# Attention in pairs of heads: scores on both row halves, values on both column halves, four slots, no loop

### Which function is being tuned?

```python
def gqa_attend(q, k, v):                       # grid attention: 8 query heads, 2 key/value heads of 64
    s = jnp.einsum('bmkgd,bskd->bkgms', q, k).astype(jnp.float32) * (HEAD_DIM ** -0.5)
    p = jax.nn.softmax(s, axis=-1).astype(v.dtype)
    return jnp.einsum('bkgms,bskd->bmkgd', p, v)
...
    # neighbourhood attention: 4 heads, a bias on the latent scores, all context keys
    s_w = jnp.einsum('bqhd,bqwhd->bhqw', q_r, k_w).astype(jnp.float32) * scale + bias_r
    s_c = jnp.einsum('bqhd,bchd->bhqc', q_r, k_c).astype(jnp.float32) * scale
    p = jax.nn.softmax(jnp.concatenate([s_w, s_c], axis=-1), axis=-1).astype(v_l.dtype)
...
    y_l = jnp.concatenate([oa_l, ob[:, n_ctx:], on_l], axis=-1) @ w_out[i]
    if need_ctx:                               # only in the first layer
        y_c = jnp.concatenate([oa_c, ob[:, :n_ctx], on_c], axis=-1) @ w_out[i]
```

### What does the change do?

Items are worked in pairs `p` (items 2p and 2p+1), whose heads lie on rows 0 to 63 and 64 to 127. The grid heads are reordered so that a pair shares a query block and has one key/value head each; `w_out`'s rows are reordered on the host to match. The score matmuls of the two items alternate, one on each row half, and so do their value matmuls, one on each column half. The exponentials and transposed copies have four slots, the local scores go into the exponentials' slots, and the loop is gone: all tiles are straight code. A pair's scores wait until both items of the pair before are exponentiated.

```diff
-                pe.wait_ge(staged_lo, i * 2 * TURN + 2)
-                scores(0)
-                scores(1)
-                for m in range(items):
-                    turns(m)
-                    if m >= 1:
-                        values(m - 1)
...
-                    if m + 2 < items:
-                        scores(m + 2)
-                values(items - 1)
+            def scores(p):
+                if p:
+                    pe.wait_ge(exped, 2 * p)
+                if p % (N_ITEM // 2) == 0:
+                    pe.wait_ge(staged_lo, 2 * (2 * p // N_ITEM) + 2)
+                u = 2 * p // N_ITEM % 2
+                for c in range(0, keys, 512):
+                    cols = slice(c, min(c + 512, keys))
+                    for n, (qs, ks) in enumerate(((b.q_hi, b.k_hi), (b.q_lo, b.k_hi), (b.q_hi, b.k_lo))):
+                        for m in (2 * p, 2 * p + 1):
+                            q, kblk, _ = head(m)
+                            mm = pe.matmul(b.sc_ps[:, m % 2, cols], qs[halves[m % 2], u, q, :], ks[halves[m % 2], kblk, cols],
                                            start=(n == 0), stop=(n == 2))
+                mm.then_inc(scored, 1)
...
+            def values(p):
+                k = p // 2
+                pe.wait_ge(copied_a, 2 * p + 2)
+                pe.wait_ge(copied_b, 2 * p + 2)
+                if p % 2 == 0 and k >= 2:
+                    pe.wait_ge(normed, k - 1)
+                for kt in range(key_tiles):
+                    for m in (2 * p, 2 * p + 1):
+                        pe.matmul(b.o_ps[halves[m % 2], k % 2, p % 2, :], head(m)[2](kt), b.pT[:, m % 4, kt, :],
                                   start=(kt == 0), stop=(kt == key_tiles - 1))
 
+                pe.wait_ge(inverted, p + 1)
+                for m in (2 * p, 2 * p + 1):
+                    mm = pe.matmul(b.o_ps[halves[m % 2], k % 2, 2 + p % 2, :], b.inv[:, m:m + 1].to_broadcast([P, HD]), g.ident,
                                    start=True, stop=True)
...
+            scores(0)
+            for p in range(pairs):
+                if p + 1 < pairs:
+                    scores(p + 1)
+                turns(2 * p)
+                turns(2 * p + 1)
+                if p:
+                    values(p - 1)
+            values(pairs - 1)
...
+            for p in range(pairs):
+                more = p + 1 < pairs
+                copy(2 * p)
+                if p >= 3 and p % 2:
+                    keep_rows((p - 3) // 2)
+                if more:
+                    exp(2 * p + 2)
+                copy(2 * p + 1)
+                if more:
+                    exp(2 * p + 3)
...
+            for p in range(pairs):
+                more = p + 1 < pairs
+                if more:
+                    maximum(2 * p + 2)
+                copy(2 * p)
+                if more:
+                    maximum(2 * p + 3)
+                copy(2 * p + 1)
+                dve.wait_ge(exped, 2 * p + 2)
+                dve.reciprocal(b.inv[:, 2 * p:2 * p + 2], b.total[:, 2 * p:2 * p + 2]).then_inc(inverted, 1)
+                if p >= 3 and p % 2:
+                    normalise((p - 3) // 2)
...
-        b.e = a.sb("at_e", [P, 2, T])
-        b.s = a.sb("at_s", [P, 2, T])
-        b.pT = a.sb("at_pT", [P, 2, NT, P])
+        b.e = a.sb("at_e", [P, 4, T])
+        b.pT = a.sb("at_pT", [P, 4, NT, P])
...
-        b.inv_rows = a.sb("at_inv_rows", [HD, 2, 4, P])
+        b.inv_rows = a.sb("at_inv_rows", [P, 2, 2, P])
...
+    paired = paired[:, [0, 4, 1, 5, 2, 6, 3, 7] + list(range(A_HEADS, D // HD))].reshape(DEPTH, D, D)
```

More of the change, by code:

```diff
@@ L637, in attend @@
 def attend(nc, g, b, block, name, tiles, first, key_tiles, local_bias, when):
-    TURN = 2
-    items, groups = TURN * N_ITEM, TURN * N_ITEM // 4
+    pairs, groups = tiles * N_ITEM // 2, tiles * N_ITEM // 4
     keys = key_tiles * P
@@ L656, in attend @@
     inverted, valued, rows_kept, normed = (g.sem(f"{name}_{n}") for n in ("inverted", "valued", "rows_kept", "normed"))
+    halves = [slice(0, HD), slice(HD, P)]
     def is_local(m):
@@ L661, in head @@
     def head(m):
-        n = m % N_ITEM
+        n, part = m % N_ITEM, m % 2
         if n < A_HEADS:
-            v = n // A_GROUP
-            return n % A_GROUP, v * HD, 0, lambda kt: g.qkv[:, kt, A_W + A_KVW + v * HD:A_W + A_KVW + (v + 1) * HD]
+            return n // 2, 0, lambda kt: g.qkv[:, kt, A_W + A_KVW + part * HD:A_W + A_KVW + (part + 1) * HD]
         h = n - A_HEADS
-        return A_GROUP + h // 2, (h % 2) * HD, 1 + h // 2, lambda kt: g.vn[:, kt, h * HD:(h + 1) * HD]
+        return A_GROUP + h // 2, 1 + h // 2, lambda kt: g.vn[:, kt, h * HD:(h + 1) * HD]
     @block.tensor
@@ L672, in _ @@
         with when(pe):
[L673 to L681, removed]
-                                           start=(n == 0), stop=(n == 2))
[L683 to L705, removed]
@@ new lines, in turns @@
+            def turns(m):
+                pe.wait_ge(exped, m + 1)
+                for kt in range(key_tiles):
+                    if kt == 0 and m > 0:
+                        pe.wait_ge(copied_a, m)
+                    if kt == ka and m > 0:
+                        pe.wait_ge(copied_b, m)
+                    half, j = (0, kt) if kt < ka else (1, kt - ka)
+                    mm = pe.transpose(b.pt_ps[:, half, j, :], b.e[:, m % 4, kt * P:(kt + 1) * P], g.ident)
+                    if kt in (ka - 1, key_tiles - 1):
+                        mm.then_inc(turned, 1)
@@ L706, in values @@
+            def values(p):
[4 more added lines that the diff above has]
+                    pe.wait_ge(normed, k - 1)
+                for kt in range(key_tiles):
+                    for m in (2 * p, 2 * p + 1):
+                        pe.matmul(b.o_ps[halves[m % 2], k % 2, p % 2, :], head(m)[2](kt), b.pT[:, m % 4, kt, :],
                                   start=(kt == 0), stop=(kt == key_tiles - 1))
-                    pe.wait_ge(inverted, i * items + m + 1)
@@ L709, in values @@
-                    mm = pe.matmul(b.o_ps[HD:P, m // 4 % 2, m % 4, :], b.inv[:, m:m + 1].to_broadcast([P, HD]), g.ident,
+                pe.wait_ge(inverted, p + 1)
+                for m in (2 * p, 2 * p + 1):
+                    mm = pe.matmul(b.o_ps[halves[m % 2], k % 2, 2 + p % 2, :], b.inv[:, m:m + 1].to_broadcast([P, HD]), g.ident,
                                    start=True, stop=True)
-                    if m % 4 == 3:
-                        mm.then_inc(valued, 1)
-                pe.wait_ge(staged_lo, i * 2 * TURN + 2)
@@ L715, in _ @@
-                scores(0)
-                scores(1)
-                for m in range(items):
-                    turns(m)
-                    if m >= 1:
-                        values(m - 1)
-                    if m + 2 == N_ITEM:
-                        pe.wait_ge(staged_lo, i * 2 * TURN + 4)
-                    if m + 2 < items:
-                        scores(m + 2)
-                values(items - 1)
+                if p % 2:
+                    mm.then_inc(valued, 1)
+            scores(0)
@@ L730, in _ @@
             act.wait_ge(b.qk_ready, NT)
[L731 to L759, removed]
@@ new lines, in exp, with keep_rows @@
+            def exp(m):
+                act.wait_ge(maxed, m + 1)
+                src, scale = (b.e[:, m % 4, 0:keys], 1.0) if is_local(m) else (b.sc_ps[:, m % 2, 0:keys], SCALE)
+                act.activation(b.e[:, m % 4, 0:keys], src, ACT.Exp, bias=b.negmax[:, m:m + 1], scale=scale,
+                               accum_out=b.total[:, m:m + 1]).then_inc(exped, 1)
+            def keep_rows(k):
+                act.wait_ge(valued, k + 1)
+                act.activation(b.inv_rows[:, k % 2, :, :], b.o_ps[:, k % 2, 2:4, :], ACT.Copy).then_inc(rows_kept, 1)
@@ new lines, in stage, with copy @@
+            def stage(u):
+                col = (first + u) * P
+                if u >= 2:
+                    act.wait_ge(scored, (u - 1) * (N_ITEM // 2))
+                act.activation(b.q_hi[:, u % 2, 0:A_GROUP, :], b.qkT[:, 0:A_GROUP, col:col + P], ACT.Copy).then_inc(staged, 1)
+                act.activation(b.q_hi[:, u % 2, A_GROUP:, :], g.fm[:, 7:9, col:col + P], ACT.Copy).then_inc(staged, 1)
+            def copy(m):
+                act.wait_ge(turned, 2 * m + 1)
+                act.activation(b.pT[:, m % 4, 0:ka, :], b.pt_ps[:, 0, 0:ka, :], ACT.Copy).then_inc(copied_a, 1)
@@ new lines, in _ @@
+            stage(0)
+            exp(0)
+            exp(1)
+            stage(1)
+            for p in range(pairs):
[8 more added lines that the diff above has]
+                    exp(2 * p + 3)
+                u = 2 * p // N_ITEM + 1
+                if 2 * p % N_ITEM == 4 and 2 <= u < tiles:
+                    stage(u)
@@ L761, in _ @@
+            for k in range((pairs - 2) // 2, groups):
+                keep_rows(k)
     @block.vector
@@ L763, in _ @@
         with when(dve):
-            n_local = TURN * C_HEADS if local_bias else 0
```

(68 more changed lines are left out.)

### What does the profiler show before the change?

One profiled execution on the slowest core, in us unless ns is written; L12 is line 12 of the kernel. 1 busy time (PEld: TensorE's weight loads), 2 busy tenths in 40 slices (PEclk: granted clock), 3 DMA queues, 4 the chain that ended last, 5 costly groups with the idle time before them and its releaser, 6 DMA issues. The chain is left out here.

```text
span 3185.6 us, 56081 instructions
## 1 busy us (share of the span) xinstructions
PE 2618.6 (82%) x23076; PEld 2056.0 (65%) x23076; DVE 1946.2 (61%) x2343; ACT 1349.7 (42%) x1506; POOL 517.5 (16%) x394
## 2 busy tenths in 40 slices
PE   3699899679575999999914998993896679999994
PEld 0599776378464677777601998782884547777772
DVE  0433555656525899899811443556555379899984
ACT  1211444323222677777612212442332256677773
POOL 0202000144112011111010111001431302111102
PEclk8899897589795999999957998996997689999996
DMA  9220000000315999999757210000003569999993
GB/s 386 97 89 8 24 0 1 4 3 4 125 54 216 348 390 374 386 384 382 283 203 306 76 47 24 1 0 4 4 4 138 212 239 382 383 381 387 378 377 135
DMA packets 119856, 576.52 MB, mean 181 GB/s; under 512 B 12205, under 2 KB 35501, under 8 KB 70189
## 3 DMA queue, kind: packets, MB, share of 16 engines
q1 hardware_dynamic: 112488, 548.46, 44.6%
q0 software_dynamic: 7168, 25.17, 3.4%
HBM read 537.85 MB, written 38.90 MB: 181 GB/s over the span
## 5 line engine op out<-in xcount | busy, mean ns | idle before, releaser
L2042 ACT ACTIVATE ff_w_hi<-ff_w_raw 128x2048 fp32r<-128x2048 f32 x376 | 720.0, 1917 | 309.2 <-PE ex_gp L1966 128.0
L2089 DVE TENSOR_TENSOR ff_w_lo<-ff_w_raw,ff_w_hi 128x2048 fp32r<-128x2048 f32 x376 | 835.4, 2283 | 14.0 <-ACT ff_w_hi L2042 14.0
L2111 POOL DMA_INDIRECT summed<-ex_ye,ex_sent x32 | 90.7, 2836 | 919.5 <-issue 683.6
L1960 PE MATMUL ex_up<-ff_w_hi,ex_xe_hi 128*96 128x512 f32 x512 | 204.3, 399 | 5.9 <-ACT ff_w_hi L2042 5.9
L1960 PE MATMUL ex_gp<-ff_w_hi,ex_xe_hi 128*96 128x512 f32 x512 | 205.3, 401 | 3.3 <-DVE ex_xe_lo L2144 3.3
L1960 PE MATMUL ex_yp<-ff_w_hi,ex_hidT_hi 128*96 128x512 f32 x512 | 204.0, 398 | 3.7 <-DVE ex_hidT_lo L2144 3.7
L1961 PE MATMUL ex_yp<-ff_w_hi,ex_hidT_lo 128*96 128x512 f32 x512 | 203.3, 397 | 0.0
L1961 PE MATMUL ex_gp<-ff_w_hi,ex_xe_lo 128*96 128x512 f32 x512 | 202.9, 396 | 0.0
L1961 PE MATMUL ex_up<-ff_w_hi,ex_xe_lo 128*96 128x512 f32 x512 | 202.1, 395 | 0.0
L583 PE MATMUL pj_ps<-pj_w_hi,pj_hT_hi 128*128 128x256 f32 (+1 forms) x576 | 163.8, 284 | 3.4 <-DVE pj_w_lo L509 3.4
L583 PE MATMUL pj_ps<-pj_w_hi,pj_hT_lo 128*128 128x256 f32 (+1 forms) x576 | 162.6, 282 | 0.0
(11 more groups left out here) (316 smaller groups left out, 6105.8 us busy)
## 6 DMA issues: line engine op xcount, KB each, us to landing
ff_w_raw<-w_e_gate SPq DMA_DIRECT2D x128, 1024.0 KB, 6.8
ff_w_raw<-w_e_up SPq DMA_DIRECT2D x128, 1024.0 KB, 9.9
ff_w_raw<-w_e_down SPq DMA_DIRECT2D x128, 1024.0 KB, 8.3
mod_w<-w_mod SPq DMA_DIRECT2D x8, 4096.0 KB, 30.0
pj_w<-w_in SPq DMA_DIRECT2D x20, 1024.0 KB, 5.4
fm<-w_mod SPq DMA_DIRECT2D x4, 4096.0 KB, 23.2
mo_w<-w_out SPq DMA_DIRECT2D x2, 4096.0 KB, 17.5
stream<-ff_h SPq DMA_DIRECT2D x16, 512.0 KB, 2.6
```

The source lines that it names most:

```text
L1960: pe.matmul(out[:, half, :], hi(2 * q + i), w_hi[:, i, cols], start=(q == 0 and i == 0), stop=False)
L2042: act.activation(f.w_hi[:, n % HI_SLOTS, :, :], f.w_raw[:, n % RAW_SLOTS, :, :], ACT.Copy).then_inc(s.hi, 1)
L2089: eng.tensor_tensor(f.w_lo[:, n % HI_SLOTS, :, :], f.w_raw[:, n % RAW_SLOTS, :, :], f.w_hi[:, n % HI_SLOTS, :, :].bitcast(F32), ALU.subtra ...
L2111: pool.indirect_dma_start(g.summed[:, :], bass.IndirectOffsetOnAxis(sent[:, u:u + 1], 0), ye[:, u, :], None, compute_op=ALU.add).then_inc( ...
```

### How long did it take before?

| what | value |
|---|---|
| profiled execution's own time | 3187.31 us |
| its span | 3185.6 us, 56081 instructions |
| mean granted TensorE clock | 0.884 |
| busy: PE, DVE, ACT | 2618.6 (82%), 1946.2 (61%), 1349.7 us (42%) |
| first scores of layer 1, of its second iteration, of layer 2 | 333.6, 428.74, 1972.1 us |
| one grid item on TensorE (timeline): scores, transposes, values | 359.88 to 361.13, to 361.93, to 363.38 us |
| VectorE on a local item: bias add, scale, maximum, negation | 0.69, 0.41, 0.95, 0.15 us |
| VectorE: negation after a maximum, copy of half a transposed item | 0.15, 0.56 us |
| ScalarE: read of the accumulated sum after an Exp | 0.19 us |
| one context item on TensorE at half clock: transposes of one to those of the next | 544.74 to 547.34 us |

### Faster or slower?

The kernel now needs 3.3% less time.

The changed kernel takes 3085.03 us (median of 4 runs, 3080.06 to 3090.08) against 3189.99 us before: a ratio of 0.9674, 95% interval 0.9654 to 0.9694, 105 us less. The forecast was 3133 us with a range of 3098 to 3172: the direction is right, the gain is nearly twice as large.

The account below looks back on a forecast made before the run. The prediction took TensorE as the old limit and the chain scores, maximum, copy, maximum, Exp as the new. Savings of 20 us in each of two layers plus 18 in the context block made 58: 3133 us, range 3098 to 3172.

Parts of the forecast that it names:

- The limit before: Both attention blocks: TensorE sets the pace, busy 69.74 of 70.00 us, at 3.5 us a head and 7.0 a pair.
- Both halves overlap: TensorE in a pair: two score and two value matmuls run together, so it needs about 4.6 us a pair.
- The new limit is the chain scores, maximum, copy, maximum, Exp: Latent pairs: scores of the next pair wait until both heads are exponentiated, so this chain replaces TensorE as limit.
- The length of that chain: Latent pairs: with handoffs about 5.7 us a grid pair, 7.8 a local one; four tiles save 14 us.
- The discount for the clock: Latent layers: 20 of 25 us counted, since TensorE idles up to 3 us in a local pair, risking half clock.
- The loop boundary: Between the latent block's two loop iterations: the drained pipeline's 11 us beyond 24 heads' worth goes away.
- The context block: First layer only, TensorE bound at half clock: a pair falls from 5.2 to about 3.7 us, 18 us for 12.
- strongest danger: Row halves do not overlap: scores 2.5 us a pair, chain 6.9 and 9.0, clock halves in gaps; 3200 us.

### Why was the prediction right in direction and 48 us short?

The main cause of the measured 105 us is that TensorE works the two heads of a pair at the same time. With the scores of both heads put on the same row half and the value matmuls issued one head after the other, everything else of the change kept, the kernel took 3200.28 us: 115 us slower than the change, and 9 us slower than the kernel before as measured beside it (3191.56). So the dropped loop, the four slots and the new order, taken together, gain nothing: what the missing loop boundary gives back, the pairs take (7.15 and 8.28 us, before 7.0). The scores' part is the larger: with one row half alone the kernel took 3169.08 us, 84 us slower than the change. With the value matmuls alone issued one head after the other it took 3120.58, 35 us slower.

Step by step:

- **The limit before (right).** The forecast took TensorE for the limit at 3.5 us a head. TensorE was busy 69.74 of 70.00 us; a pair's scores now last 1.25 instead of about 2.5 us, and the time fell.
- **Both halves overlap (right).** Forecast: TensorE needs about 4.6 us a pair. Its scores (1.25 us), transposes without their waits (0.88 and 0.88) and values (1.68) add up to about 4.7 us.
- **The new limit is the chain scores, maximum, copy, maximum, Exp (right).** With half of the value matmuls left out the time moved by 1.4 us, to 3083.60; with half of each maximum left out it fell by 19 us, to 3066.08. TensorE is close behind in a grid pair: there only 0.25 us of the 0.8 taken off the maxima came through.
- **The length of that chain (wrong; the largest miss).** The forecast summed the rows to 1.3 + 1.11 + 0.56 + 1.1 + 1.1 = 5.17 us and then put 0.5 us of handoffs on top: 5.7 us a grid pair, 7.8 a local one. Measured were 5.18 and 7.26. The term that failed is the 0.5 us of handoffs. In the traced grid pair the steps last 5.10 us together; the gaps between them, 0.36 us in all (the longest 0.14 before the next scores and 0.11 before the first maximum), are nearly paid back by records that overlap, 0.28 us in all (the copy starts at 382.77 while the negation's record of 382.70 still runs to 382.85). So the handoffs add 0.1 us and not 0.5. The 0.5 us too many in 48 latent pairs is 25 us.
- **The discount for the clock (wrong).** The forecast took 5 us a layer off, because TensorE would idle up to 3 us in a local pair and fall to half clock. In a local pair of the changed kernel the idle time comes in three pieces, 0.34, 1.09 and 0.94 us, and the granted clock was 1.00 from 350 to 470 us, with TensorE busy for 98 of the 120. The only half clock is at the start of each latent block, 10 us of it, against 12 at the start and 12 more behind the loop boundary before. That is 10 us of the miss.
- **The loop boundary (right, slightly small).** Forecast 11 us a layer. What a latent block has beyond its four tiles fell from 19.1 (188.3 less 4 x 42.3) to 7.2 us (148.0 less 4 x 35.2), 12 us a layer. Emptying the changed block once at the same place, with no loop instruction, cost 18 us over both layers, 15 of them seen in the blocks: TensorE stood still for 2.15 and 3.31 us and then ran 6.5 us at half clock. So the emptied pipeline is most of the 24 us, not the loop's instructions; the other 6 to 9 us were not taken apart.
- **The context block (pair too short, clock not foreseen).** Forecast 18 us, measured 22.4; that they are so near is in part luck. At half clock a pair takes 3.95 us (forecast 3.7, before 5.2), so the 12 pairs alone would have given 15 us. From about 510 us on the clock is full and a pair takes 2.65, which by these pair times gave some 6 us more (an estimate). The clock's return was not foreseen, and its place differs from trace to trace; with the scores on one row half it did not return, and the block took 60.3 us instead of 45.3.

58 us of forecast plus 25 (handoffs), 10 (clock), 2 (boundary) and 4 (context block) is 99 of the 105 us. Another 2 us is that a tile took 42.3 us before and not 42. The rest is within the spread of the runs (10 us from the fastest to the slowest of the changed kernel).

The forecast's strongest danger, row halves that do not overlap while the rest works, was priced at 3200 us. The kernel that has just this, all scores on one row half, took 3169.08: 31 us less. Its pairs lasted 6.22 and 8.28 us, where the bad case had 6.9 and 9.0, again with a handoff margin that did not show; four tiles in two layers make 33 us of that. The fall of the clock in the bad case did come in part: 32 us at half clock in the first latent block (23 at its start, later 3 and 6.5) instead of 10. That the kernel with the values in turn as well took 3200.28 is a coincidence with the 3200 and no support for it.

### What carries over to other kernels?

Small matmuls on different halves of the array are worth pairing when TensorE sets the pace: two heads' scores cost one head's time here. Once they are paired, look for the chain between engines that the waits enforce and add up its rows as they stand. Before adding a margin for handoffs, look in the trace whether neighbouring records overlap; here they did, and the margin of 0.5 us a pair was the largest error. Undoing an overlap by order of issue is not enough of a test, since matmuls of the two heads still ran together (0.95 us for both heads' scores in the context block); put both on the same half. And compare pair lengths in the trace beside the total times, as the clock's changes move the total by several microseconds.

### What did the runs show of the hardware?

- Score matmuls of the second head started ahead of the first head's last ones, against the order in the kernel's code. Three matmuls on rows 0 to 63 followed by three on rows 64 to 127 took 0.95 us at half clock, the same as the alternating order and as one head's three alone, and their records run two by two; with 512 and 256 columns the pair took 1.83 us, with everything on one half 2.30. The Trainium skill, "TensorE: Matmul & The Clock Gate", Part 3, The mechanism, says that matmuls start and end strictly in program order; these records (0.95 us for both heads, started two by two) differ from it, unless a later compile step had changed the order, which no run here shows. The Trainium skill, "TensorEngine Tiling (Array Packing)", Key Properties, says that different tiles can load weights and multiply in parallel; the 1.25 us for two heads' scores, against 2.30 on one half, agree with it.
- Column halves overlap less completely than row halves: the values of a pair took 1.68 us against 1.45 us for one head, scores 1.25 against 1.25.
- The granted clock came back to full inside the context block when its pairs took 3.95 us, and did not where they took 4.58 us (one row half: 0.50 from 516 to 570 us, TensorE busy 48.62 of 54 us). In kernels whose context block is the same code it came back 11 us after the block's first scores (half of the values left out in the latent block) and 31 us after them (half-width maxima there). What decides it was not tried.
- At the start of a latent block, after an idle time of TensorE (4.77 us in the change, ended by VectorE's staging of the queries), the granted clock was 0.50 for the first 10 us; with all scores on one row half it was 0.50 for 23 us.
